# Residual's gain and offset rows on VectorE instead of GpSimd, and a stage-end wait of the down projections moved by one unit

### What is the reference?

```python
def layer_norm(x, g, b):
    xf = x.astype(jnp.float32)
    mu = jnp.mean(xf, -1, keepdims=True)
    var = jnp.mean(jnp.square(xf - mu), -1, keepdims=True)
    return ((xf - mu) * lax.rsqrt(var + LN_EPS) * g + b).astype(x.dtype)

def conv_ffn(x, w_up, conv_w, conv_b, w_down):
    h = causal_dwconv(x @ w_up, conv_w, conv_b)
    u, g = _split(h, [D_FF, D_FF])          # D_FF = 2816
    return (u * jax.nn.silu(g)) @ w_down

for i in range(DEPTH):                      # DEPTH = 2
    ...
    x = layer_norm(ALPHA * x + mix, ln_mix_g[i], ln_mix_b[i])
    x = layer_norm(ALPHA * x + conv_ffn(x, ffn_w_up[i], ffn_conv_w[i], ffn_conv_b[i], ffn_w_down[i]), ln_ffn_g[i], ln_ffn_b[i])
...
h = rmsnorm(x, ln_mix_g_2[l])               # the next block's first step
...
x = x + jnp.square(jax.nn.relu(h @ w_mlp_up[l])) @ w_mlp_down[l]
```

### What was edited?

GpSimd's `residual_pool` goes. `residual_dve` applies one row (0: gain, 1: offset) to one chunk; VectorE calls it after the even units of the up stages' loop bodies 1 to 4, after each of the first eight weight steps of foxqk, and for all four chunks in down1. Second, in the down projections the wait for `stage_end` moves from unit 1 to unit 2 (p counts units), and unit 1 waits instead for ScalarE's last copies out of PSUM (`copied`, or `relu` in the two later nets).

```diff
-    def residual_pool(pool, s, GB, n):
-        pool.wait_ge(s.turned, s.at.turned + KT)
-        pool.wait_ge(gb, 32 * n)
-        for c in range(NC_):
-            pool.tensor_tensor(X[:, c, :], X[:, c, :], GB[:, 0, :], ALU.mult)
-            pool.drain()
-            pool.tensor_tensor(X[:, c, :], X[:, c, :], GB[:, 1, :], ALU.add)
-        pool.drain()
+    def residual_dve(dve, GB, row, chunk):
+        dve.tensor_tensor(X[:, chunk, :], X[:, chunk, :], GB[:, row:row + 1, :] if not isinstance(chunk, int) else GB[:, row, :],
+                          (ALU.mult, ALU.add)[row])
...
-            if behind and i == 0 and u == 1:
+            if behind is not None and p == 1:
+                pe.wait_ge(*behind)
+            if behind is not None and p == 2:
                 pe.wait_ge(stage_end, 4 * passed["pe"])
...
# ffn_up_dve
-        def body(i):
+        dve.wait_ge(gb, rows_loaded)
+
+        def body(i, chunk=None):
             for u in range(4):
...
+                elif chunk is not None:
+                    residual_dve(dve, GBA, jj, chunk)
-        loop(dve, name, body, peel=1)
+        body(0)
+        with dve.Fori(1, 1 + NC_) as i:
+            body(i, ds(i - 1, 1))
+        with dve.Fori(1 + NC_, size[name][1]) as i:
+            body(i)
...
# foxqk_stage_dve
+                if n == 0:
+                    dve.wait_ge(gb, 64)
+                residual_dve(dve, GBB, n % 2, n // 2)
+                dve.drain()
...
# down1_norms
-            for c in range(ON_POOL, NC_):
+            dve.wait_ge(gb, 128)
+            for c in range(NC_):
                 dve.wait_ge(n.z, n.at.z + c + 1)
-                dve.wait_ge(gb, 128)
-                dve.tensor_tensor(X[:, c, :], X[:, c, :], GBB[:, 0, :], ALU.mult)
+                residual_dve(dve, GBB, 0, c)
                 dve.drain()
-                dve.tensor_tensor(X[:, c, :], X[:, c, :], GBB[:, 1, :], ALU.add)
-                if c == ON_POOL:
-                    dve.wait_ge(r.y, r.at.y + ON_POOL)
+                residual_dve(dve, GBB, 1, c)
                 dve.drain().then_inc(r.y, 1)
...
-        def f_pool(pool):
-            pool.wait_ge(gb, 128)
-            for c in range(ON_POOL):
-                pool.wait_ge(n.z, n.at.z + c + 1)
-                pool.tensor_tensor(X[:, c, :], X[:, c, :], GBB[:, 0, :], ALU.mult)
-                pool.drain()
-                pool.tensor_tensor(X[:, c, :], X[:, c, :], GBB[:, 1, :], ALU.add)
-                pool.drain().then_inc(r.y, 1)
```

More of the change, by code:

```diff
@@ L684, in bank_done, with rows_pe @@
         return wait
-    def rows_pe(pe, name, ah, al, lead, behind=False, tail=None, fresh=True, arrives=None):
+    def rows_pe(pe, name, ah, al, lead, behind=None, tail=None, fresh=True, arrives=None):
         n = size[name][1]
@@ L819, in ffn_up_act, with ffn_up_dve @@
         loop(act, name, body, peel=1)
-    def ffn_up_dve(dve, l, s):
+    def ffn_up_dve(dve, l, s, rows_loaded):
         name = f"up{l}"
@@ L1757, in head_rows @@
         pool.memset(NC2[:, :].bitcast(F32), 0.0)
-        residual_pool(pool, n1, GBB, 2)
     def lower(hh):
@@ L2814, in build, with with_norm @@
     rl = turn(norm_s, z=NC_, turned=KT, hi=KT, xl=KT)
-    def with_norm(name, ah, al, n, lead, gains, g, b, behind=False, fresh=True, nxt=None):
+    def with_norm(name, ah, al, n, lead, gains, g, b, behind=None, fresh=True, nxt=None):
         tail = tail_of(name)
@@ L2854, in down1_norms @@
         wait = bank_done(tail)
-        ON_POOL = 2
         def f_pe(pe):
-            rows_pe(pe, name, FH, FL, lead, True, tail)
+            rows_pe(pe, name, FH, FL, lead, (f1.copied, f1.at.copied + 4 + 2 * FT), tail)
             pe.wait_ge(n.z, n.at.z + 1)
@@ L2916, in f_dve @@
                                          in1=XH[:, f, :], op0=ALU.mult, op1=ALU.subtract).then_inc(r.xl, 1)
-        def f_pool(pool):
-            pool.wait_ge(gb, 128)
-            for c in range(ON_POOL):
-                pool.wait_ge(n.z, n.at.z + c + 1)
-                pool.tensor_tensor(X[:, c, :], X[:, c, :], GBB[:, 0, :], ALU.mult)
-                pool.drain()
-                pool.tensor_tensor(X[:, c, :], X[:, c, :], GBB[:, 1, :], ALU.add)
-                pool.drain().then_inc(r.y, 1)
-        return f_pe, f_act, f_dve, f_pool, AHEAD
+        return f_pe, f_act, f_dve, None, AHEAD
     def out2_norm():
@@ L2942, in arrives @@
                     pe.wait_ge(mg.free, KT)
-            rows_pe(pe, name, MXH, MXL, lead, False, tail, True, arrives)
+            rows_pe(pe, name, MXH, MXL, lead, None, tail, True, arrives)
             for c in range(NC_):
@@ L3034, in build @@
         (lambda e: ffn_up_pe(e, 0, f0, tiles_pe(e, n0, X), e0),
-         lambda e: ffn_up_act(e, 0, f0), lambda e: ffn_up_dve(e, 0, f0), lambda e: residual_pool(e, n0, GBA, 1), AHEAD),
-        with_norm("down0", FH, FL, n1, 4, gain_rows(GBB, "ln_ffn_g", "ln_ffn_b", 0), C_LFG, C_LFB, True),
+         lambda e: ffn_up_act(e, 0, f0), lambda e: ffn_up_dve(e, 0, f0, 32), None, AHEAD),
+        with_norm("down0", FH, FL, n1, 4, gain_rows(GBB, "ln_ffn_g", "ln_ffn_b", 0), C_LFG, C_LFB, (f0.copied, f0.at.copied + 4 + 2 * FT)),
         (foxqk_pe, foxqk_stage_act, foxqk_stage_dve, head_rows, AHEAD),
@@ L3041, in build @@
         (lambda e: ffn_up_pe(e, 1, f1, tiles_pe(e, n2, X), e1),
-         lambda e: ffn_up_act(e, 1, f1), lambda e: ffn_up_dve(e, 1, f1), lambda e: residual_pool(e, n2, GBA, 3), AHEAD),
+         lambda e: ffn_up_act(e, 1, f1), lambda e: ffn_up_dve(e, 1, f1, 96), None, AHEAD),
         down1_norms(),
@@ L3050, in build @@
         mlp_up("mupa", ua, 0, after=lambda pe: tiles_pe(pe, rl, X), beside=(square_sum_act, square_sum_dve)) + (AHEAD,),
-        (lambda e: rows_pe(e, "mdna", MH, ML, 4, True), lambda e: split_only(hi, e, "mdna"), mdna_dve, None, AHEAD),
+        (lambda e: rows_pe(e, "mdna", MH, ML, 4, (ua.relu, ua.at.relu + 2 + 16)), lambda e: split_only(hi, e, "mdna"), mdna_dve, None, AHEAD),
         mlp_up("mupb", ub, 4, free=(fin.added, NC_), added=mdna_rest_dve) + (AHEAD,),
-        (lambda e: rows_pe(e, "mdnb", MH, ML, 0, True, last_tail), lambda e: split_only(hi, e, "mdnb"), last_down_dve, None),
+        (lambda e: rows_pe(e, "mdnb", MH, ML, 0, (ub.relu, ub.at.relu + 2 + 16), last_tail), lambda e: split_only(hi, e, "mdnb"), last_down_dve, None),
     ]
```

### Where does the old version spend its time?

How to read it: one execution, slowest core, us unless ns; L and a number is a source line. 1 busy time by engine, 2 the same in 40 slices (tenths; PEclk the granted TensorE clock), 3 DMA queues, 4 the chain that set the end, 5 groups by cost and what they waited for, 6 DMA issues and landing times. The chain is left out here.

```text
span 2596.6 us, 33572 instructions
## 1 busy us (share of the span) xinstructions
PE 2495.5 (96%) x12131; PEld 1978.8 (76%) x12131; DVE 1404.7 (54%) x1984; ACT 971.0 (37%) x1707; POOL 247.5 (10%) x342
## 2 busy tenths in 40 slices
PE   9999997999999999989999899899998999999999
PEld 7877786888787876778878678578886567888887
DVE  6655437777426245677752468645645664442432
ACT  4333423333313345333331333634334662331331
POOL 0000003000004013300000110200100550000000
PEclk9999999999999999989999899899999999999999
DMA  4222231333332320233333133032222002333333
GB/s 132 80 72 74 81 106 57 97 97 97 105 97 70 100 66 25 65 89 97 97 105 97 57 94 90 17 121 82 74 77 78 1 1 74 89 98 97 90 96 105
DMA packets 278500, 210.90 MB, mean 81 GB/s; under 512 B 12228, under 2 KB 234097, under 8 KB 278385
## 3 DMA queue, kind: packets, MB, share of 16 engines
q1 hardware_dynamic: 270465, 198.64, 26.1%
q10 hardware_dynamic: 7920, 10.70, 1.2%
HBM read 207.22 MB, written 2.10 MB: 81 GB/s over the span
## 5 line engine op out<-in xcount | busy, mean ns | idle before, releaser
L153 DVE TENSOR_TENSOR WL<-RAW,WH 128x1024 fp32r<-128x1024 f32 x354 | 439.2, 1241 | 816.8 <-ACT WH L148 811.0
L148 ACT ACTIVATE WH<-RAW 128x1024 fp32r<-128x1024 f32 x362 | 382.8, 1058 | 1062.9 <-PE PS L159 590.2
L160 PE MATMUL PS<-XH,WH 128*128 128x512 f32 x1568 | 622.4, 397 | 26.3 <-DVE WL L153 15.9
L161 PE MATMUL PS<-XL,WH 128*128 128x512 f32 x1568 | 614.7, 392 | 0.0
L162 PE MATMUL PS<-XH,WL 128*128 128x512 f32 x1568 | 614.5, 392 | 0.0
L160 PEld LDWEIGHTS PS<-XH,WH 128*128 128x128 f32 x1568 | 296.8, 189 | 94.3 <-DVE WL L153 17.4
L162 PEld LDWEIGHTS PS<-XH,WL 128*128 128x128 f32 x1568 | 296.7, 189 | 63.0
L161 PEld LDWEIGHTS PS<-XL,WH 128*128 128x128 f32 x1568 | 297.1, 189 | 60.6 <-issue 1.0
L157 PE MATMUL PS<-WH,XH 128*128 128x512 f32 x416 | 165.8, 398 | 6.0 <-DVE CPOS L2587 2.7
L158 PE MATMUL PS<-WH,XL 128*128 128x512 f32 x416 | 163.4, 393 | 0.0
L159 PE MATMUL PS<-WL,XH 128*128 128x512 f32 x416 | 163.4, 393 | 0.0
(11 more groups left out here) (489 smaller groups left out, 3633.5 us busy)
## 6 DMA issues: line engine op xcount, KB each, us to landing
RAW<-in_ffn_w_up SPq DMA_DIRECT2D x88, 512.0 KB, 3.7
RAW<-in_w_in SPq DMA_DIRECT2D x60, 512.0 KB, 3.5
RAW<-in_ffn_w_down SPq DMA_DIRECT2D x44, 512.0 KB, 3.7
RAW<-in_sc_ssm_w_in SPq DMA_DIRECT2D x42, 512.0 KB, 3.6
RAW<-in_w_mlp_up SPq DMA_DIRECT2D x32, 512.0 KB, 4.0
RAW<-in_w_mlp_down SPq DMA_DIRECT2D x32, 512.0 KB, 3.3
RAW<-in_fox_w_in SPq DMA_DIRECT2D x24, 512.0 KB, 3.6
RAW<-in_sc_ssm_w_out SPq DMA_DIRECT2D x16, 512.0 KB, 3.6
```

What stands on the lines that cost most here:

```text
L148: act.activation(WH[:, slot, :], RAW[:, slot, :], ACT.Copy).then_inc(hi_ready, 1)
L153: dve.tensor_tensor(WL[:, slot, :], RAW[:, slot, :], WH[:, slot, :], ALU.subtract).then_inc(lo_ready, 1)
L160: pe.matmul(o, wh, ah, start=first, stop=False)
L161: pe.matmul(o, wh, al, start=False, stop=False)
```

### What were the times without the change?

| what | before |
|---|---|
| median time | 2598.97 us |
| profiled execution: time, span | 2598.46 us, 2596.6 us |
| mean granted TensorE clock | 0.985 |
| PE busy | 2495.5 us (96%) |
| DVE busy | 1404.7 us (54%) |
| ACT busy | 971.0 us (37%) |
| POOL busy | 247.5 us (10%) |
| POOL, lines 665 and 667 (24 operations) | 63.7 us |

### What was predicted before the run?

TensorE was taken to bound the kernel, so only its waits count. The terms -22.9 - 6 - 3 + 2 sum to -30 us, giving 2569 us, likely range 2561 to 2579.

### What happened to the run time?

The kernel now needs 1.1% less time.

The changed kernel takes 2570.84 us (median of four runs, 2566.82 to 2572.95) against 2599.35 us (the median of the kernel before with a fourth run): a ratio of 0.9887, 95% interval 0.987 to 0.9904, so 28.5 us less. The profiled execution took 2568.89 us with a span of 2567.1 us and a mean granted clock of 0.991.

The account below looks back on a forecast made before the run.

Parts of the forecast that it names:

- TensorE's waits for weights at the head of the up stages come back, 22.9 us, with 6 us of clock: Head of both up stages: nearly all 22.9 us of TensorE's waits return, plus 6 us of clock for both stages.
- VectorE's added steps are almost hidden in the up stages: Up stages: VectorE's chain grows to roughly 11 us a pair against TensorE's 10.9, absorbed by double-buffered weights over eight pairs.
- In the down projections, TensorE's wait for the end of the stage before, moved by one unit, gives 3 us: down0 and down1: the later stage-end wait lifts 2.2 us from each, part returns; 3 us gained with the clock.
- The row steps cost nothing in foxqk: foxqk: VectorE's eight added steps of about 1.23 us are hidden.
- In down1 VectorE's eight row steps in series cost 2 us: down1: VectorE does four chunks in series, ending near 1472.1 instead of 1470.1, on TensorE's path: about 2 us more.
- The way to slower, VectorE as the pace of the up stages with a lowered clock behind each wait: Up stages: 16 pairs, each waiting 1.3 us plus 1.8 us lowered clock, cost 50 us, near 2619 us; slower: chance 0.03.

### Why was the prediction right, and which of its terms were off?

The main cause of the gain is that GpSimd no longer runs beside VectorE at the head of the two up stages. With the whole change made, but GpSimd kept busy there with eleven products that nothing waits for, the kernel took 2600.0 us, 1.0005 times the kernel before (0.9995 to 1.0014), where the change as it is has 0.9887: the entire gain was lost. What the engines do to each other is seen in the durations. VectorE's taps take 0.54 and 0.75 us alone; beside GpSimd operations of 2.13 us each they took 2.07 and 2.15 us. VectorE is not slowed by a share; each of these taps lasts about as long as one of GpSimd's operations. The Trainium skill, "SBUF — State Buffer", section "SBUF: two separate sides", says that VectorE and GpSimd share a pair of ports as an exclusive lock that is held for a whole instruction, against VectorE operations that run in a two-port mode, or that read two SBUF tensors while GpSimd's operation reads SBUF, and that the other engine blocks meanwhile; these durations agree.

Point by point, with the forecast of 2569 us against 2570.84 measured, and -30 us against -28.5:

- **TensorE's waits for weights at the head of the up stages come back, 22.9 us, with 6 us of clock.** Right. None of these waits is left; six short ones later in the stages, 2.4 us in all, are new. With the row steps left out as well, the two up stages took 238.7 us each against 253.4 and 254.9 us before: 30.9 us gained, against 28.9 us forecast. The clock was at 0.83 and 0.91 in the two 20 us windows around up0's long wait and is at 1.00 in both now.
- **VectorE's added steps are almost hidden in the up stages.** This is the term that was mis-sized: it was put at nothing and is 5.9 us, the 2.9 to 3.0 us by which each up stage got shorter when the steps were left out. VectorE's chain for a pair of units was put at 11 us against TensorE's 10.9, a difference that buffering would absorb over eight pairs. In the trace of the kernel after the chain takes 11.3 to 11.7 us a pair, two waits for ScalarE of 0.7 and 0.9 us included. The lead that the buffers hold lasted for the first two of the four bodies (21.8 us each in up0); the next two took 22.9 us each, at the pace of VectorE's chain, and TensorE begins to wait; its recorded waits show 2.4 of the 5.9 us. Which part of its chain the forecast had too short is not known, as it gave no rows for the 11 us.
- **In the down projections, TensorE's wait for the end of the stage before, moved by one unit, gives 3 us.** Right in size, as far as the noise lets it be seen. Alone it took the kernel to 2595.99 us from 2598.07 (ratio 0.998 to 1.0); by the trace 2.5 us come back from down0's stretch and 1.1 us from down1. A wait of 2.2 us became one of 1.3 us at the next unit, because its weights are prepared by engines that still stop at the stage's end. The two later nets showed no wait before, and gained none.
- **The row steps cost nothing in foxqk.** Right: TensorE had no wait for them there, and the kernel after is ahead of the kernel before by 15.5 us both at its first weight step there (820 us in the trace before) and at the load of the gain rows behind the attention (1025 us).
- **In down1 VectorE's eight row steps in series cost 2 us.** Right: with chunks 0 and 1 given back to GpSimd, TensorE's wait for the scaled rows was 6.9 us instead of 9.0. The whole of down1 took 151.4 us instead of 154.2, but with the same series it took 152.8 us in the kernel with GpSimd kept busy in the up stages, so the 0.7 us beyond the wait is not shown to be its price.
- **The way to slower, VectorE as the pace of the up stages with a lowered clock behind each wait:** the first half happened, in small. The waits are 0.5 us at most, and the clock stayed at 1.00 in every 20 us window of these bodies.

By the stage lengths the sum is -30.9 + 5.9 - 3.6 + 2.8 = -25.8 us. The measured -28.5 us is 2.7 us more. That the total came within 2 us of the forecast is in part luck: the steps in the up stages cost 5.9 us that were put at nothing, and against that the head of the up stages gave 2.0 us more than forecast and the rest lies outside the stages that the change touches. The runs of the changed kernel spread over 6 us, and in the five traces with the moved wait the part behind down1, where their code is the same, took from 1096.8 to 1103.8 us, so this rest is likely variation between executions; what causes it was not tried.

### What carries over to other kernels?

Work on GpSimd is not free because nobody waits for it: where VectorE is on the path and reads SBUF, look in the timeline for VectorE operations that have several times their usual length, and see whether GpSimd is busy in that stretch. Work that moves to VectorE should be set against the length of VectorE's whole chain per unit, its waits for other engines included, rather than against its busy share: at 13 to 15 us busy in 20, 1.2 us more in each 11 us was already too much. And an operation that gives GpSimd a head start on a serial path can still be worth keeping there: the same move paid in the two up stages, did nothing in foxqk, and cost about 2 us in down1.

### What did the runs show of the hardware?

The slowing by GpSimd is selective. In the kernel before, at the end of down1, GpSimd worked from 1455.56 us on; VectorE's timeline in that stretch, after GpSimd's first row:

```profile
1455.56 2.40 POOL L2922 TENSOR_TENSOR X<-X,GBB 128x1024 f32<-128x1024 f32 x1 [345.85 <-ACT X L626]
```

```profile
1456.51 0.68 DVE L592 BATCH_NORM_STATS2 STAT<-X 128x6 f32<-128x512 f32 x1
...
1458.24 0.69 DVE L589 SCALAR_TENSOR_TENSOR X<-X,PS 128x512 f32<-128x512 f32 x1 [0.77 <-PE PS L159]
...
1464.14 3.21 DVE L2905 TENSOR_TENSOR X<-X,GBB 128x1024 f32<-128x1024 f32 x1
```

The statistics, with one SBUF operand, and the sum of an SBUF and a PSUM operand keep the 0.68 and 0.69 us that they have without GpSimd (0.68 and 0.69 us in the kernel after); the product and the sum of two SBUF operands take 2.40 us (line 2903, at 1461.67 us) and 3.21 us (line 2905) instead of 1.22. One SBUF operand does not make an operation safe, though: the first tap reads one tensor and a column of factors, and took 2.62 us instead of 0.54 beside GpSimd; what sets it apart from the statistics no run here shows. In down1 GpSimd's first two operations and the start of its third ran beside steps that it does not slow, which fits the 2.1 us by which TensorE's wait is shorter with GpSimd's share.

TensorE's granted clock was below its full level of 2.4 GHz in the 20 us window of the kernel before that held the waits of 3.5 and 8 us in up0 (0.83), and at it in the windows of the kernel after with waits of at most 0.5 us (1.00).
